# Gathering the next quad of experts inside the present one, with more filler matmuls and a finer first load, in a streaming-encoder block

### Which function is being tuned?

```python
h = rmsnorm(x, mix_norm_g)
proj = h @ w_in                       # 2048 x 10240, float32
A = stick_breaking(q_sb, k_sb, v_sb)  # 8 heads of 128
B = differential_attention(...)       # 8 heads, rope, per-head rmsnorm
x = x + (sigmoid(g_sb) * (A @ w_sb) + sigmoid(g_da) * (B @ w_da)) @ w_out
h2 = rmsnorm(x, ffn_norm_g)
# top-1 group of 4, then top-2 experts of its 8; every expert is a SwiGLU of width 512
y[t] = sum(share[t, e] * ((silu(h2[t] @ w_gate[e]) * (h2[t] @ w_up[e])) @ w_down[e]) for e in chosen(t))
out = rmsnorm(x + y, final_norm_g)
```

### What was edited?

- Selection and gather of quad n+1 are done in quad n: VectorE builds the selection ahead of the up matmuls' end, TensorE gathers all 16 columns of chunks behind the hidden transposes and ahead of the down matmuls, and VectorE and ScalarE copy them out there. The down matmuls wait for these copies, as they write the same banks. Only quad 0 gathers its own tokens as before.
- Filler matmuls that nobody reads: 40 in place of 32 ahead of the rank matmuls, 16 in place of 8 behind them, 8 more behind the first gather of quad 0, and 6 at the very start.
- The mixer's gain is loaded from the SyncE queue, not GpSimd's; the first x block (256 columns) and the first piece of weights (512 columns) are transfers of their own, and the first split matmuls wait only for one turned x block and not two.

```diff
@@ loads (SyncE)
         sp.dma_start(cst[:, 0:P], consts[:, 0:P]).then_inc(s_id, 16)
+        sp.dma_start(g16[:, 0, :], mix_g[0].rearrange("(c p) -> c p", p=P)).then_inc(s_mg, 16)
+        sp.dma_start(x0[:, :, 0:T], x_rows[:, :, 0:T]).then_inc(s_x0, 16)
+        sp.dma_start(ring[0][:, 0:PIECE], w_in_c[0, :, 0, 0:PIECE]).then_inc(s_w0, 16)
...
@@ GpSimd
-        pool.dma_start(g16[:, 0, :], mix_g[0].rearrange("(c p) -> c p", p=P)).then_inc(s_mg, 16)
...
@@ TensorE, start
         pe.wait_ge(s_id, 16)
+        for _ in range(6):
+            pe.matmul(ps[:, 7, 0:P], ident, ident, start=True, stop=True)
         pe.wait_ge(s_mg, 16)
...
         turn_x(0)
-        turn_x(1)
         pe.wait_ge(s_gtT, 1)
         for c in range(PT):
...
+            if c == 2:
+                turn_x(1)
...
@@ TensorE, routing
-        keep_busy(KEEP_BUSY)
+        keep_busy(KEEP_BUSY + 8)
...
-        keep_busy(KEEP_BUSY // 4)
+        keep_busy(KEEP_BUSY // 2)
...
@@ TensorE, a quad
-            pe.wait_ge(s_sel, it + 1)
-            pe.wait_ge(s_yd, 2 * it + 1)
-            pe.wait_ge(s_ya, 2 * it + 1)
-            pe.wait_ge(s_add, 8 * it + 4)
-            gather(0, range(0, 2))
+            if isinstance(it, int):
+                pe.wait_ge(s_sel, 1)
+                pe.wait_ge(s_yd, 1)
+                pe.wait_ge(s_ya, 1)
+                gather(0, range(0, 2))
+                keep_busy(8)
...
             mm.then_inc(s_ht, 1)
+            if not final:
+                pe.wait_ge(s_sel, it + 2)
+                pe.wait_ge(s_yd, 2 * it + 1)
+                pe.wait_ge(s_ya, 2 * it + 1)
+                pe.wait_ge(s_add, 8 * it + 4)
+                gather(0, range(0, 2))
+                gather(0, range(2, 4))
+                for b in range(1, 4):
+                    gather(b)
             pe.wait_ge(s_hT, it + 1)
             pe.wait_ge(s_sw, it + 1)
+            if not final:
+                pe.wait_ge(s_xd, 3 * it + 6)
+                pe.wait_ge(s_xa, 2 * it + 4)
...
@@ VectorE, a quad
+            if not final:
+                select(it + 1)
             dve.wait_ge(s_swt, it + 1)
...
             dve.tensor_tensor(hid, hid, ps[:, 1, :].rearrange("s (p c) -> s c p", c=4), ALU.mult).then_inc(s_hS, 1)
+            if not final:
+                take_gathered(1, 0, 2, 3, it + 1)
+                take_gathered(2, 2, 4, 4, it + 1)
+                take_gathered(4, 8, 12, 6, it + 1)
...
@@ ScalarE, a quad
             act.copy(hT4, ps[:, 0, :]).then_inc(s_hT, 1)
+            if not final:
+                take_gathered(it + 1)
```

More of the change, by code:

```diff
@@ L268, in build @@
     s_id = sem("identity_landed")
+    s_x0, s_w0 = sem("x_first_columns_landed"), sem("first_piece_landed")
     s_part = [sem(f"first_chunk_quarter{k}_landed") for k in range(3)]
@@ L368, in _ @@
         sp.dma_start(cst[:, 0:P], consts[:, 0:P]).then_inc(s_id, 16)
+        sp.dma_start(g16[:, 0, :], mix_g[0].rearrange("(c p) -> c p", p=P)).then_inc(s_mg, 16)
+        sp.dma_start(x0[:, :, 0:T], x_rows[:, :, 0:T]).then_inc(s_x0, 16)
+        sp.dma_start(ring[0][:, 0:PIECE], w_in_c[0, :, 0, 0:PIECE]).then_inc(s_w0, 16)
         for c in range(4):
             cols = slice(c * PIECE, (c + 1) * PIECE)
-            sp.dma_start(x0[:, :, cols], x_rows[:, :, cols]).then_inc(s_xk[c], 16)
             if c == 0:
-                for k in range(4):
+                sp.dma_start(ring[0][:, PIECE:2 * PIECE], w_in_c[0, :, 0, PIECE:2 * PIECE]).then_inc(s_part[0], 16)
+                sp.dma_start(x0[:, :, T:PIECE], x_rows[:, :, T:PIECE]).then_inc(s_xk[0], 16)
+            else:
+                sp.dma_start(x0[:, :, cols], x_rows[:, :, cols]).then_inc(s_xk[c], 16)
+            if c == 0:
+                for k in range(1, 4):
                     sp.dma_start(ring[0][:, k * 1024:(k + 1) * 1024], w_in_c[0, :, k, 0:1024]).then_inc(
@@ L566, in turn_x @@
         def turn_x(j):
-            if j % 2 == 0:
+            if j == 0:
+                pe.wait_ge(s_x0, 16)
+            elif j == 1:
+                pe.wait_ge(s_xk[0], 16)
+            elif j % 2 == 0:
                 pe.wait_ge(s_xk[j // 2], 16)
@@ L864, in step @@
                 for c in range(8):
-                    if i == 0 and c == 2:
+                    if isinstance(it, int) and i == 0 and c == 2:
                         gather(0, range(2, 4))
                         gather(1, range(0, 2))
+                    if i == 0 and c == 2:
                         pe.wait_ge(s_xd, 3 * it + 2)
-                    if i == 0 and c == 4:
+                    if isinstance(it, int) and i == 0 and c == 4:
                         gather(1, range(2, 4))
@@ L885, in step @@
                             mm.then_inc(s_used, 1)
-                if i == 1:
+                if isinstance(it, int) and i == 1:
                     gather(2)
@@ L1009, in _ @@
         h_rest(0)
-        h_rest(1)
         for c in range(PT + AHEAD):
+            if c == 4:
+                h_rest(1)
             if 8 <= c < PT and c % 8 in (0, 2):
@@ L1018, in _ @@
                 cols = slice(k * 1024, (k + 1) * 1024)
+                if k == 0:
+                    dve.wait_ge(s_x0, 16)
                 dve.wait_ge(s_xk[2 * k], 16)
@@ L1359, in step, with select, take_gathered @@
             rk = rank[:, :, bass.ds(q * QUAD, QUAD)]
[L1360 to L1374, removed]
+            def select(jt):
+                rj = rank[:, :, bass.ds(jt % NQ * QUAD, QUAD)]
+                for m in range(TB):
+                    ins = dve.tensor_tensor(selE[:, m], iota_e.unsqueeze(1).to_broadcast([P, QUAD, SLOTS]),
+                                            rj[:, m, :].unsqueeze(2).to_broadcast([P, QUAD, SLOTS]), ALU.is_equal)
+                    if m == 1:
+                        link(ins)
+                dve.wait_ge(s_rs, H + 2)
+                dve.wait_ge(s_gath, 5 * jt)
+                for m in range(TB):
+                    ins = dve.tensor_scalar(selG[:, m, :], selE[:, m].rearrange("p e s -> p (e s)"),
+                                            rs[:, m:m + 1], None, ALU.mult)
+                ins.then_inc(s_sel, 1)
+            def take_gathered(n, c0, c1, bank, jt=it):
+                dve.wait_ge(s_gath, 5 * jt + n)
                 src = ps[:, bank, c0 % 4 * P:(c0 % 4 + c1 - c0) * P].rearrange("p (c s) -> p c s", s=P)
@@ L1379, in step @@
             if isinstance(it, int):
+                select(0)
+            if isinstance(it, int):
                 exp_arguments()
                 dve.wait_ge(s_gain, 16)
-            take_gathered(1, 0, 2, 3)
-            if isinstance(it, int):
+                take_gathered(1, 0, 2, 3)
                 steps()
-            take_gathered(2, 2, 4, 4)
-            if isinstance(it, int):
+                take_gathered(2, 2, 4, 4)
                 shares()
@@ L1394, in step @@
             link(dve.tensor_scalar(rk, rk, -float(SLOTS), None, ALU.add))
-            take_gathered(4, 8, 12, 6)
+            if isinstance(it, int):
+                take_gathered(4, 8, 12, 6)
+            if not final:
+                select(it + 1)
             dve.wait_ge(s_swt, it + 1)
@@ L1458, in rounded @@
             if isinstance(i, int) and i == 0 and c < 8:
-                if c % 2 == 0:
+                if c < 2:
+                    act.wait_ge((s_w0, s_part[0])[c], 16)
+                elif c % 2 == 0:
                     act.wait_ge(s_part[c // 2] if c < 6 else landed[0], 16)
@@ L1490, in _ @@
         h_rounded(0)
-        h_rounded(1)
         for c in range(PT + AHEAD):
+            if c == 4:
+                h_rounded(1)
             if 8 <= c < PT and c % 8 in (0, 2):
@@ L1498, in _ @@
                 cols = slice(k * 1024, (k + 1) * 1024)
+                if k == 0:
+                    act.wait_ge(s_x0, 16)
                 act.wait_ge(s_xk[2 * k], 16)
@@ L1657, in step, with take_gathered @@
         def step(it, final=False):
[L1658 to L1664, removed]
+            def take_gathered(jt):
+                for b in (1, 3):
+                    act.wait_ge(s_gath, 5 * jt + (b + 2))
+                    for k in range(4):
+                        c = 4 * b + k
+                        ins = act.activation(xgT[:, c, :], ps[:, 4 + b, k * P:(k + 1) * P], ACT.Copy,
+                                             scale=gE[:, c:c + 1])
+                    ins.then_inc(s_xa, 1)
+            if isinstance(it, int):
+                take_gathered(0)
             act.wait_ge(s_used, it * QCH + (MRING + 12))
```

### What did one profiled run look like?

How to read it: one execution, slowest core, us unless ns; L and a number is a source line. 1 busy time by engine, 2 the same in 40 slices (tenths; PEclk the granted TensorE clock), 3 DMA queues, 4 the chain that set the end, 5 groups by cost and what they waited for, 6 DMA issues and landing times.

```text
span 1642.0 us, 18425 instructions
## 1 busy us (share of the span) xinstructions
PE 1296.7 (79%) x7002; PEld 810.0 (49%) x7002; DVE 532.5 (32%) x1008; ACT 417.3 (25%) x800; POOL 37.3 (2%) x62
## 2 busy tenths in 40 slices
PE   7999999999999999995754855855855855846745
PEld 6888888877887888751321321321321411411411
DVE  4655567666667665410200200200200101101003
ACT  4544445656566554410000000000000000000001
POOL 2000001010100000000000000000000000000001
PEclk9999999999999999997887877877877877877878
DMA  9555545444444647799999999999999999999996
GB/s 341 211 192 205 203 168 192 154 154 153 153 154 175 235 156 285 293 376 431 428 399 432 400 423 433 402 431 431 402 430 432 402 431 431 402 432 430 403 429 256
DMA packets 76923, 529.12 MB, mean 322 GB/s; under 512 B 4592, under 2 KB 4800, under 8 KB 53200
## 3 DMA queue, kind: packets, MB, share of 16 engines
q1 hardware_dynamic: 76080, 524.87, 78.5%
q0 software_dynamic: 800, 3.66, 0.7%
HBM read 526.42 MB, written 2.10 MB: 322 GB/s over the span
## 4 chain that ended last, share of the span: by engine, by line
PE 62%; DMA 32%; DVE 2%; issue 2%; SPq 1%; ACT 1%; DVEq 0%; ACTq 0%; POOLq 0%
DMA arena<-in_w_up 16%; DMA arena<-in_w_down 14%; PE ps L556 12%; PE ps L558 12%; PE ps L557 12%; PE ps L877 11%; PE ps L904 5%; PE ps L843 3%; PE ps L831 3%; DMA arena<-in_w_gate 1%; SPq L461 1%; PE ps L546 0%; ACT late L1662 0%; DMA g<-in_mix_norm_g 0%; DVE split L976 0%
## 5 line engine op out<-in xcount | busy, mean ns | idle before, releaser
L976 DVE TENSOR_TENSOR split<-arena,split 128x512 fp32r<-128x512 f32 x448 | 307.2, 694 | 239.9 <-ACT split L1464 237.4
L556 PE MATMUL ps<-split 128*128 128x512 f32 x896 | 359.0, 401 | 4.6 <-DVE split L976 2.6
L558 PE MATMUL ps<-split 128*128 128x512 f32 x896 | 350.6, 391 | 0.0
L557 PE MATMUL ps<-split 128*128 128x512 f32 x896 | 349.9, 390 | 0.0
L1464 ACT CAST split<-arena 128x512 fp32r<-128x512 f32 x448 | 275.3, 623 | 274.7 <-PE ps L558 274.0
L877 PE MATMUL ps<-arena,late 128*32 128x512 f32 x1776 | 277.4, 694 | 80.3 <-DMA arena<-in_w_up 78.0
L877 PE MATMUL ps<-late 128*32 128x512 f32 x264 | 148.4, 730 | 71.9 <-DMA arena<-in_w_gate 56.9
L904 PE MATMUL ps<-arena 128*32 128x512 f32 x896 | 145.7, 720 | 68.1 <-DMA arena<-in_w_down 68.1
L556 PEld LDWEIGHTS ps<-split 128*128 128x128 f32 x896 | 168.9, 189 | 39.3 <-issue 3.9
L558 PEld LDWEIGHTS ps<-split 128*128 128x128 f32 x896 | 168.7, 188 | 36.5
L557 PEld LDWEIGHTS ps<-split 128*128 128x128 f32 x896 | 169.2, 189 | 32.3
(11 more groups left out here) (255 smaller groups left out, 664.6 us busy)
## 6 DMA issues: line engine op xcount, KB each, us to landing
arena<-in_w_up SPq DMA_DIRECT2D x61, 2048.0 KB, 22.4
arena<-in_w_down SPq DMA_DIRECT2D x52, 2048.0 KB, 23.7
arena<-in_w_gate SPq DMA_DIRECT2D x48, 2048.0 KB, 18.5
arena<-in_w_in SPq DMA_DIRECT2D x39, 2048.0 KB, 7.5
late<-in_w_gate SPq DMA_DIRECT2D x15, 2048.0 KB, 13.3
arena<-in_w_out SPq DMA_DIRECT2D x8, 2048.0 KB, 7.7
late<-in_w_down SPq DMA_DIRECT2D x8, 2048.0 KB, 15.5
arena<-in_w_branch_sb SPq DMA_DIRECT2D x4, 2048.0 KB, 8.4
```

The lines of the kernel that those rows point to most:

```text
L556: pe.matmul(o, xH[:, kc, cols], wH[b], start=start, stop=False)
L557: pe.matmul(o, xL[:, kc, cols], wH[b], start=False, stop=False)
L558: mm = pe.matmul(o, xH[:, kc, cols], wL[b], start=False, stop=stop)
L976: dve.tensor_tensor(wL[b], piece_of_ring(c), wH[b].bitcast(F32), ALU.subtract).then_inc(s_wl, 1)
```

### What were the times without the change?

| what | before |
|---|---|
| median of three runs | 1642.03 us (1641.97 to 1642.32) |
| the profiled execution: its own time, its span | 1644.09 us, 1642.0 us |
| TensorE busy, DMA mean rate over the span | 1296.7 us (79%), 322 GB/s |
| bytes moved | 529.12 MB |
| the chain that ended last, by engine | PE 62%, DMA 32% |
| first split matmul (L556) starts | 11.67 us |
| second half of a quad's down weights is awaited until | 784.26, 904.34, 1023.63, 1143.19, 1262.63, 1382.03, 1501.59 us |
| in the quad from 1143.19 us: up weights of its first half awaited until | 1181.99 us |
| loads of its third group of weights issued from | 1182.27 us |
| second up group awaited until | 1223.73 us |
| first half of its down weights awaited until | 1243.17 us |

### What was predicted before the run?

Behind the dense part the weight stream was taken to bound the kernel, the dense part itself TensorE. From 1642 us, 20 for seven quad changes, 1.3 for fillers and 2 for the start came off: 1618.5 us, between 1613 and 1628.

### Did it help?

The edit saved 1.2% of the run time.

| what | before | after |
|---|---|---|
| median of four runs | 1642.17 us (1641.97 to 1644.08) | 1622.28 us (1620.54 to 1624.90) |
| ratio, 95% interval | | 0.9878 (0.9861 to 0.9895) |
| the profiled execution, its span | 1644.09 us, 1642.0 us | 1624.90 us, 1623.1 us |
| chain that ended last | PE 62%, DMA 32% | PE 58%, DMA 37% |
| first split matmul starts | 11.67 us | 9.61 us |

The kernel became 19.9 us faster. Up to the end of quad 0 the profiled execution gained nothing (785.11 against 784.26 us); the whole difference comes after that, 2.8 us for each of seven changes from one quad to the next.

What follows compares the result with a forecast made beforehand.

Steps and rivals of the forecast that it cites:

- two small terms: Outside the quad changes: 1.3 us from added fillers in quad 0's routing and 2 us from earlier first loads.
- The main cause: Quad changes: gather between first gate matmuls frees slots late, leaving a hole in the weight stream; moving it saves 20 us.
- The rate without the hole: Weight stream over a whole quad: 433 GB/s in place of 421, so 116.2 us in place of about 119.5.
- The gather in its new place: Behind the hidden transposes: 64 matmuls, 14.5 us; first down half ends at 1258 or 1260, before the second lands at 1262.6.
- The danger named: First down half at half clock throughout: ends at 1265, ring dry nearly 5 us, about 1652 us; slower given 0.04.
- The start: Kernel start: gain's load held TensorE until 6.8 us; that load and one x block less save some 2 us.
- The routing fillers: Quad 0: added fillers close gaps ahead of the first 16 gate matmuls (3.64 us); about 1.5 us less 0.2.
- the 0.2 us set down for the fillers' time: Quad 0's routing: cost of the added filler matmuls, taken off their gain of about 1.5 us if the clock holds.

### Why the prediction held for the quads and missed two small terms

**The main cause.** The weights of the experts stream through a ring of eight slots, and a slot is loaded again only once TensorE has used it. Before the change the gather stood between the first gate matmuls of a quad, so that the first four slots came free when the ring had just run dry: in the quad from 1143.19 us the next loads were issued at 1182.27 us, and the last transfer in flight had landed by 1181.99. The stream fell to 131 GB/s for 2 us (from 1182 to 1184) and later came back to over 430. The gather's move alone took 20.1 us off (1644.27 to 1624.20 us), and the quads went from about 119.5 to 116.9 us. Delaying the freeing again, by 11.6 us of filler matmuls in the place where the gather had stood, brought the time back to 1642.16 us and the quads to 119.2 on the mean, though the gather stayed moved; half as many fillers cost nothing (1622.98 us). With the loads issued 34.2 us behind a quad's start or earlier (from one landing of the last down weights to the next) a quad took 116.7 us, at 38.3 us 118.4, at 39.1 (the kernel before) 119.4 and at 39.9 us 120.1. So neither gather work nor TensorE time as such was paid for, but the moment at which the slots come free.

**The rate without the hole.** The forecast took 433 GB/s from an undisturbed stretch and gave 116.2 us for a quad where the whole was closed; that would have been 3.3 us a change, yet 2.9 us for each of seven changes were taken, 20 us, without a reason for the difference. Measured: 431 GB/s over 119 us, 2.8 us a change, 19.6 us by the trace. With 431 in place of 433 the same division gives 116.8 us, so the way of working it out held, and part of the closeness of 2.9 to 2.8 is luck. The Trainium skill, "DMA: Bandwidth & Descriptors", section "Where 436 GB/s comes from", puts the fabric's ceiling at 435.2 GB/s; the 431 here lie just under it. The same section lets the HBM side bind at about 358 GB/s for such loads, a stack's rate shared by two cores; here one core ran, the measurement is above that, and it decides.

**The gather in its new place.** Forecast: 14.5 us, and a first down half that ends a few microseconds before the second half lands. Measured: 14.1 us, the slots loaded again 4.1 to 5.5 us before that landing in quads 1 to 6. The danger named, that the first half of the down matmuls runs at the lower clock throughout and dries the ring there, did not come: in the quad from 1135.54 us its 64 matmuls followed the gather at the higher clock, from 1240.84 to about 1248 us.

**The start, forecast at 2 us.** The first split matmul came 2.06 us earlier (9.61 in place of 11.67 us). About 0.5 of that only moved, as the second x block's transposes (0.44 us) now stand between the split matmuls; 1.5 us are left at 280 us and at 502 us. In the profiled execution of the change they were then lost, as eight split matmuls took 0.43 us and not 0.23 behind 505 us. In a run of the changed kernel with 52 further fillers in each later quad, whose code up to there is the same, they took 0.23 and the lead was kept (649.09 us before, 647.57 there). So the term was over-sized: it went by executions and was at best 1.5 us.

**The routing fillers, forecast at 1.3 us.** The fillers were to close the gaps in TensorE's work ahead of quad 0's first gate matmuls: 1.5 us if the clock holds, less 0.2 for their own time. The first 16 gate matmuls did fall from 3.64 to 1.92 us. Where the clock held in the routing, the 40 fillers ahead of the rank matmuls took 4.37 us, and the second half of quad 0's down weights came 1.7 us earlier. In the profiled execution of the change the clock fell near 693 us, behind rests of 0.78 and 0.77 us that the kernel before has too, the fillers took 6.17 us, and the first gather began at 704.97, 2.9 us later than before; 1.7 us of that are the fillers' own time in front of the rank matmuls, the rest slower matmuls ahead of them. With the old fillers in the routing the changed kernel took 1622.23 us against 1621.95 with the new ones: nothing that can be told apart, though in those two the clock held in the routing and the lead of 1.7 us reached the last quad, where the same 80 down matmuls took 11.76 us with the new fillers and 10.37 with the old. The step that failed is the 0.2 us set down for the fillers' time: at the lower clock it was 1.7 us, and it took the gain with it.

**The sum.** 1618.5 us were forecast (1642 - 20 - 1.3 - 2, as it stands, is 1618.7), 1622.28 measured, within the range; of the 3.3 us given to start and routing, the profiled execution of the first comparison shows none. Fillers and first loads without the gather's move gave 2.6 us (0.9974 to 0.9993 of the time), so they are worth something there; on top of the move no gain of theirs is shown. On another chip the whole change took 22.8 us off (1644.79 to 1621.95 us), with an interval of the ratio that overlaps that of the first comparison. How much of the difference between 19.9 and 22.8 us is noise, how much the chip and how much such clock drops, stays open.

### What carries over to other kernels?

In a ring of prefetched weights compare two moments, not two durations: when the slots come free, and when the transfers already issued run out. Work may stand on the consumer's path at no cost as long as the first comes a few microseconds before the second. Here the transfers ran out 38.8 us after the last down weights of the quad before had landed; an issue at 34.2 us cost nothing, at 38.3 us 1.7 us a quad, and at 39.9 us 3.4 us. So move long blocks to a place where four other transfers are still in flight. Filler matmuls in front of dependent work should be sized so that they end in time at the lower clock too (here 40 took 4.37 us at the higher clock and 6.17 us where it fell).

### What was not expected of the hardware?

The clock of TensorE differs between executions of the same code at the same place. TensorE had rested for 1.93 us until 504.33 in the changed kernel and until 504.34 in a run of it with 52 further fillers in each later quad; the split matmuls from 505.83 went to 0.43 us each (1.2 GHz) for eight of them in the first and stayed at 0.23 (2.4 GHz) in the second. Of the six profiled executions with this front part, all with the same rest of 1.93 us, three had such a drop within a few microseconds of it (granted clock of 0.66, 0.66 and 0.76 from 505 to 510 us) and three had none (1.00). The Trainium skill, "TensorE: Matmul & The Clock Gate", section "Part 1: The HAM clock gate (the "warmup" mystery)", says of a kernel's start that the number of slow matmuls varies from run to run for one kernel; these two traces show the like in the middle of one, eight slow matmuls against none. So a gain of one or two microseconds that rests on the clock can't be read from one profile.
